# The input projection's pieces behind a level's second burst, in the levels of a triangular inverse

**Trace summary.** How to read it: one execution, slowest core, us unless ns; L and a number is a source line. 1 busy time by engine, 2 the same in 40 slices (tenths; PEclk the granted TensorE clock), 3 DMA queues, 4 the chain that set the end, 5 groups by cost and what they waited for, 6 DMA issues and landing times.

```text
span 3155.5 us, 61214 instructions
## 1 busy us (share of the span) xinstructions
PE 3024.5 (96%) x25598; PEld 2890.8 (92%) x25598; DVE 1298.1 (41%) x2011; ACT 969.6 (31%) x1820; POOL 996.6 (32%) x452
## 2 busy tenths in 40 slices
PE   8999999998999999999999989999999889999998
PEld 8999997886999999899999988888988778999997
DVE  3212244335621222621213657767277756212135
ACT  2111126333411211411111445544345434111113
POOL 3333343222423333533333511111311105333332
PEclk9999999999999999999999989989999979999999
DMA  3222221222112222212222201111111202122222
GB/s 134 74 78 77 81 81 54 82 75 91 61 65 77 74 81 74 81 67 74 74 81 79 81 30 67 67 64 63 69 70 64 70 27 83 61 79 76 81 74 86
DMA packets 63472, 230.61 MB, mean 73 GB/s; under 512 B 8385, under 2 KB 12353, under 8 KB 59906
## 3 DMA queue, kind: packets, MB, share of 16 engines
q1 hardware_dynamic: 58050, 200.27, 18.1%
q10 hardware_dynamic: 5184, 26.74, 2.4%
HBM read 209.76 MB, written 17.22 MB: 72 GB/s over the span
## 4 chain that ended last, share of the span: by engine, by line
PE 82%; DVE 11%; issue 4%; ACT 3%; POOL 0%; DVEq 0%; ACTq 0%; POOLq 0%
PE gem L253 57%; PE gem L759 10%; PE gem L454 4%; PE msc L744 1%; PE msc L1410 1%; DVE work L623 1%; DVE work L1729 1%; DVE msc L640 1%; DVE work L1826 1%; DVE work L646 1%; PE msc L1402 1%; PE msc L1377 1%; PE msc L954 1%; DVE work L1929 1%; PE msc L962 1%
## 5 line engine op out<-in xcount | busy, mean ns | idle before, releaser
L309 POOL TENSOR_TENSOR wl<-raw,wh 128x1024 fp32r<-128x1024 f32 x312 | 782.8, 2509 | 1918.5 <-ACT wh L281 1888.6
L281 ACT CAST wh<-raw 128x1024 fp32r<-128x1024 f32 x302 | 317.1, 1050 | 1366.8 <-PE gem L253 1347.7
L253 PE MATMUL gem<-xh,wh 128*128 128x320 f32 x2592 | 590.6, 309 | 0.3 <-POOL wl L309 0.3
L253 PE MATMUL gem<-xh,wl 128*128 128x320 f32 x2592 | 590.7, 309 | 0.0
L253 PE MATMUL gem<-xl,wh 128*128 128x320 f32 x2592 | 590.4, 309 | 0.0
L253 PEld LDWEIGHTS gem<-xh,wh 128*128 128x128 f32 x2592 | 433.6, 188 | 0.5 <-issue 0.5
L253 PEld LDWEIGHTS gem<-xl,wh 128*128 128x128 f32 x2592 | 433.4, 188 | 0.0
L253 PEld LDWEIGHTS gem<-xh,wl 128*128 128x128 f32 x2592 | 433.2, 188 | 0.0
L378 DVE TENSOR_TENSOR work<-work,gem 128x640 f32<-128x640 f32 x88 | 72.3, 821 | 870.8 <-PE gem L253 847.2
L253 PE MATMUL gem<-hh,wh 128*128 128x320 f32 x1264 | 288.6, 310 | 1.1 <-DVE hl L1193 1.1
L253 PE MATMUL gem<-hh,wl 128*128 128x320 f32 x1264 | 288.2, 309 | 0.0
(11 more groups left out here) (305 smaller groups left out, 4115.2 us busy)
## 6 DMA issues: line engine op xcount, KB each, us to landing
raw<-wstream SPq DMA_DIRECT2D x368, 512.0 KB, 3.5
work<-gdn_s ACTq DMA_DIRECT2D x8, 1024.0 KB, 4.9
gdn_s_out<-work ACTq DMA_DIRECT2D x8, 1024.0 KB, 5.5
work<-gla_s ACTq DMA_DIRECT2D x4, 1024.0 KB, 7.0
gla_s_out<-work ACTq DMA_DIRECT2D x4, 1024.0 KB, 3.9
x<-x_in SPq DMA_DIRECT2D x2, 1280.0 KB, 8.1
y_out<-x SPq DMA_DIRECT2D x16, 160.0 KB, 1.8
gdn_p_out<-work ACTq DMA_DIRECT2D x8, 128.0 KB, 5.9
```

Source lines behind the costliest of these rows:

```text
L253: mm = pe.matmul(gem[:, par, s, 0:HALF], w, r[:, k, s * HALF:(s + 1) * HALF], start=(k == 0 and n == 0), stop=(k == kts - 1 and n == 2))
L281: act.copy(wh[:, par, :], raw[:, par, :]).then_inc(hi_ready.sem, hi_ready.by)
L309: pool.tensor_tensor(wl[:, par, :], raw[:, par, :], wh[:, par, :].bitcast(F32), ALU.subtract)\
```

**Timings so far.**

| | before |
|---|---|
| time, median of 3 runs | 3152.33 us (3150.79 to 3152.61) |
| the profiled execution's own time | 3157.33 us |
| its span | 3155.5 us |
| mean granted TensorE clock | 0.977 |
| PE, TensorE's matmuls, busy | 3024.5 us (96%) |
| DVE, VectorE, busy | 1298.1 us (41%) |
| ACT, ScalarE, busy | 969.6 us (31%) |
| POOL, GpSimd, busy | 996.6 us (32%) |

**Reference program.**

```python
kb = kc * bc[..., None]
m = jnp.where(strict, jnp.einsum('bhid,bhjd->bhij', kb, kc) * decay, 0.0)
rhs = jnp.concatenate([kb * jnp.exp(gcum)[..., None], vc * bc[..., None]], axis=-1)
sol = lax.linalg.triangular_solve(eye + m, rhs, left_side=True, lower=True, unit_diagonal=True)
...
qkv, z, a, bt = jnp.split(x @ w_in, [...], axis=-1)     # the input projection
```

**Change tried.** The bound between the two stretches of pieces of each level moves to its start, so that no piece stands behind the first burst. The pieces behind the second burst are three in levels 1 and 2, and two in levels 3 to 6; they were two in levels 1 and 2 and one in levels 3 to 6.

```diff
-        LEVEL_PARTS = {1: (18, 19, 21), 2: (21, 22, 24), 3: (24, 25, 26), 4: (26, 27, 28), 5: (28, 29, 30),
-                       6: (30, 31, 32)}
+        LEVEL_PARTS = {1: (18, 18, 21), 2: (21, 21, 24), 3: (24, 24, 26), 4: (26, 26, 28), 5: (28, 28, 30),
+                       6: (30, 30, 32)}
```

**Effect.** The kernel now needs 0.64% more time.

The change made the kernel slower: 3171.38 us (3166.70 to 3176.05, 4 runs) against 3152.47 us (3150.79 to 3152.65, 4 runs) before, a ratio of 1.0064 with a 95% interval of 1.0052 to 1.0076: a small loss, but clear of the noise. The prediction's range (3143 to 3179 us) holds it; its likeliest case, no measurable change at 3156 us, did not come.

The account below looks back on a forecast made before the run. The prediction took TensorE's in-order stream to bound levels 1 to 3 and VectorE to end last in levels 4 to 6. It summed 3152.3 + 0 + 0 + 4 to about 3156 us, range 3143 to 3179.

Parts of the forecast that it names:

- likeliest case: Whole kernel: no measurable change, about 3156 us; chance 0.43 of a time within 0.2%.
- the cut's bare latency eats the saved switch: Levels 1 to 3: 0.15 to 0.2 us of waiting for the cut lies bare, offsetting the saved switch; 0 us a level.
- the waits of levels 4 to 6 stay: Levels 4 to 6, where VectorE ends last: as many pieces between second bursts as before, so TensorE's waits are unchanged; 0 us.
- the stops inside the second burst: Second bursts: 5.9 us in 8 unexplained waits may grow with 160 small matmuls back to back; put at 4 us.
- the clock may fall in three more heads: Seven heads: barer stretches bring an 8.4 us clock loss to three more, 25 us, giving 3177 us; chance of slower 0.37.

**Why the prediction was right in its range and wrong in its likeliest case.**

In each level TensorE runs two bursts of small matmuls; the change moved the pieces of the input projection that stood between them behind the second. The main cause of the 19 us is idle time of TensorE at and in the second bursts, which no piece breaks up any more, and the granted clock that fell to 1.2 GHz behind it. In the profiled executions the seven heads' stops inside second bursts, which are taken for waits for instructions, grew from 4.1 to 10.7 us, the wait before level 6's second burst from 4.2 to 7.9, and the time at half clock from 17 to 34. Over all runs the mean granted clock was 0.975 after the change and 0.981 before. With the pieces moved in levels 4 to 6 alone the kernel took 3170.3 us against 3151.8, and TensorE waited 13.7 us instead of 7.2 for VectorE's cut in level 4; with moved pieces in levels 1 to 3 alone it took 3157.7. With the pieces of levels 4 to 6 moved, but bursts of half as many instructions and VectorE's work shortened, so that neither stops nor long waits were left, no half-clock time was seen and the kernel took 3150.5 us.

- That the cut's bare latency eats the saved switch: right, within 0.1 us a level. Where no stop fell, level 2 took 4.66 us after and 4.72 before. With half the instructions in the bursts and levels 1 to 3 moved, the kernel gained 10 us (3158.3 to 3147.9), but those longer bursts cover the cut.
- That the waits of levels 4 to 6 stay because the number of pieces between second bursts does, and the sum there is 0: this step failed. The wait of level 4 in front of the cut, read as 8.2 us, was 7.2 in the seven heads that the change touches. The interval between second bursts did stay (5.42 us in the second head between levels 3 and 4, before and with levels 4 to 6 moved), but a piece that had run inside the wait for nothing now ran behind level 6 and cost 0.88 us a head, some 6 us. In the whole change that is balanced in front of level 1's second burst, where a piece went away: 1.05 us from burst to burst instead of 2.19. What is not balanced is the wait itself: with the pieces of levels 4 to 6 alone moved it was longer and in one piece, up to 2.4 us, and half-clock time began in or behind it in six of seven heads.
- That the stops inside the second burst, put at 5.9 us, may grow by 4 us: the direction was right, the term too small. The 5.9 held 1.9 us of the eighth head, which has no pieces to move; in the other seven the stops grew by 6.6 us, from 4.1 to 10.7, and the clock fell behind some of them, which the 4 us left out.
- That the clock may fall in three more heads, for 25 us: the right mechanism, given only as the other side and not as the likeliest case. Each dip was priced at 8.4 us, the clock that it lost; but the head of before that had it took 33.5 us through its levels and the other six 28.4 to 29.0, so it cost some 5, since part of it fell into idle time. After the change four more heads had dips, and shorter ones: 34 us at half clock in five heads against 17 in one. That more but smaller dips left the time inside the range is luck in part: two errors of size offset each other. The step that failed is the sum, which took the clock as unchanged although the change takes away the work that had filled TensorE's waits. The trace of before gave the hint: its one dip began right behind its longest wait in level 4, 1.6 us.

How the 19 us divide into clock and idle time is known in bounds only. The span times what the mean granted clock lacks to 1 is 61 us before (78 runs) and 78 after (4 runs), so an estimated 18 us more of full clock were lost; this is the most that the clock can have cost, since half clock inside idle time costs nothing. At the rate of the one dip of before, 5 us for 8.4 lost, it would be some 10. By these estimates the clock is between half and nearly all of the 19 us. What makes it fall behind one idle time and not behind another isn't settled: of two stops of 1.8 us at the same place of the second head, it fell behind the one with levels 1 to 3 alone moved and not behind the one of the whole change. That a stretch of two bare bursts needs idle time to lose the clock is shown for level 6 (14 heads without the wait, none with half clock that began behind it); for level 4 it is shown only with 64x64 blocks.

The Trainium skill, "Runtime: NRT & Kernel Launch", section "Instruction fetch mechanics", says that instructions come in 16 KiB blocks of 256 and that crossing a boundary is mostly hidden. The trace agrees on the block (transfers of 16,384 bytes in the instruction queue) but not on the hiding: with two bursts of 80 small matmuls back to back, stops of 0.9 to 2.1 us were left in levels 1 to 3, and they went when the bursts had half as many instructions.

**What to carry to other kernels.**

Filler work in an in-order stream pays where the engine would wait, even if each switch to it costs 0.2 us, as here; before moving it, find the levels in which another engine ends last, and leave a piece in front of that wait. Price the wait in two ways: by its length, and by the clock that may fall behind it, since here matmuls ran at 0.73 us a pair instead of 0.46 for a while after a wait of 2.35 us. Long runs of tiny matmuls can also outrun their instructions: here a piece between two bursts kept the stops shorter, and blocks of twice the width left none. When time depends on the clock, look at the granted clock of every run and not only at the profiled one.

**What the runs showed of the hardware that was not expected.**

The wait of level 4 is partly GpSimd's doing. VectorE makes one tile behind level 3 (L1876, 512 columns). In the eighth head of the kernel before, with no GpSimd work beside it, it takes 0.65 us; in the third head it takes 2.62 while GpSimd splits weights. First VectorE's two rows, then GpSimd's in the third head (start us, us, what):

```profile
2066.46 2.62 DVE L1876 TENSOR_TENSOR work<-work,cs 128x512 f32<-128x512 f32 x1
```

```profile
2557.13 0.65 DVE L1876 TENSOR_TENSOR work<-work,cs 128x512 f32<-128x512 f32 x1
```

```profile
2066.14 2.38 POOL L309 TENSOR_TENSOR wl<-raw,wh 128x1024 fp32r<-128x1024 f32 x1 [10.58 <-ACT wh L281]
```

VectorE ends at 2069.08, 0.56 us after GpSimd's 2068.52, and in each of the seven heads it ended 0.54 to 0.56 us after a GpSimd instruction that had begun before it, though it took from 2.0 to 2.6 us: it stood until GpSimd was done. An eighth of the columns still took 1.1 to 2.1 us beside GpSimd with VectorE's work cut short, and 0.18 in the eighth head alone. The Trainium skill, "SBUF — State Buffer", section "SBUF: two separate sides", states that the two engines share a port pair as an exclusive lock, where a VectorE instruction with two inputs in SBUF meets a GpSimd one that reads SBUF, and that the loser blocks for the whole instruction; this trace agrees, with 0.65 against 2.62 us.
